# Routing of a two-layer trunk's expert layer, rebuilt block by block, and the last job and final norm in halves

### What is the reference?

```python
x = x + jnp.concatenate([lru_out, attn_out], axis=-1) @ w_out[l]
h2 = rmsnorm(x, norm_ffn[l])
...
logits = (t @ router_w).astype(jnp.float32)          # t = h2, 256 tokens, 8 experts
top_v, top_i = lax.top_k(logits, TOP_K)              # TOP_K = 2
top_w = jax.nn.softmax(top_v, axis=-1)
gates = jnp.sum(jax.nn.one_hot(top_i, N_EXPERTS) * top_w[..., None], axis=1)
for e in range(N_EXPERTS):                           # d_ff = 1792 for each expert
    out = out + gates[:, e:e + 1] * swiglu(t, wg[e], wu[e], wd[e])
...
return rmsnorm(x, norm_final)
```

### What was edited?

- Mixer's end: `rows_turn` transposes the raw residual rows of a block, the first block's between the last two chunks of the mixer's output product; the split follows straight from PSUM, without gain and row scale.
- Logits: GpSimd multiplies the router's weights by the gain, splits them and lays high and low side by side; tokens are on partitions, 16 small products for each block, the rows' scale goes only into the gap of the two best.
- Gather: the rows carry the gain (`norm_rows`), so the gathered rows are copied and split unscaled, four tiles at a time. GpSimd, not VectorE, subtracts the f16 part (`left`). The counts are f16 products. The gather starts on `sel` alone; `sel_low` follows.
- Order: chunk 1's split comes after the rows' cast and the selection, chunk 2's after the gather; the gate columns are computed there too.
- End: the last scatter, the sums and the final norm run by halves of 512 columns, with four stores.

```diff
                 pool.tensor_tensor(tb[:], tb[:], xc[:], ALU.mult).then_inc(gated_input_ready, 1)
                 if l == DEPTH - 1:
 
+                    pool.dma_start(rw, router_w[0].rearrange("(k p) e -> p k e", p=P)).then_inc(router_in, 16)
+                    pool.wait_ge(router_in, 16)
+                    step(pool.tensor_tensor(rw_scaled, rw, params[:, 24:32].unsqueeze(2).to_broadcast([P, KT, E]), ALU.mult))
+                    step(pool.tensor_copy(rw_parts[:, :, 0, :], rw_scaled))
+                    pool.tensor_tensor(rw_parts[:, :, 1, :], rw_scaled, rw_parts[:, :, 0, :].bitcast(F32),
+                                       ALU.subtract).then_inc(router_split, 1)
                     pool.wait_ge(lru_done, 2 * DEPTH)
-                    pool.dma_start(rw.rearrange("p (k e) -> p k e", k=KT), router_w[0].rearrange("(k p) e -> p k e", p=P)).then_inc(router_in, 16)
-                    pool.dma_start(grow, norm_final.partition_broadcast(P)).then_inc(gain_row_in, 16)
+                    pool.dma_start(gain_row[:], norm_ffn[l].partition_broadcast(P)).then_inc(ffn_gain_in, 16)
+                    pool.dma_start(grow, norm_final.partition_broadcast(P)).then_inc(final_gain_in, 16)
                     step(pool.memset(before, 1.0))
-                    pool.affine_select(out=before, in_=before, compare_op=ALU.is_gt, fill=0.0, base=0,
-                                       pattern=[[1, P]], channel_multiplier=-1)
-                    pool.memset(ones, 1.0)
+                    step(pool.affine_select(out=before, in_=before, compare_op=ALU.is_gt, fill=0.0, base=0,
+                                            pattern=[[1, P]], channel_multiplier=-1))
+                    pool.tensor_copy(before_h[:], before)
+                    pool.memset(ones_h[:], 1.0)
+                    pool.tensor_copy(ident_h[:], ident[:])
                     pool.iota(slot, pattern=[[1, P]], base=0, channel_multiplier=0,
                               allow_small_or_imprecise_dtypes=True).then_inc(constants_made, 1)
                 rms(2 * l + 1)
 
-            pool.wait_ge(block_normed, NB * 3 + 1)
-            pool.tensor_copy(ident_h[:], ident[:]).then_inc(constants_made, 1)
+            for b in range(NB):
+                pool.wait_ge(parts_made, b + 1)
+                pool.tensor_tensor(left[:, b, :], xn[:, b, :], xg[0][:, b, :], ALU.subtract).then_inc(part_subtracted, 1)
             rms(2 * DEPTH)
 
 
                     act.wait_ge(lru_done, 2 * l + k + 1)
                     act.activation(act_hi[:, 2 * k:2 * k + 2, :], ts[:, 2 * k:2 * k + 2, :], ACT.Copy).then_inc(lru_hi_made, 1)
                 f0 = EXPERT0 if l else FIRST["dense", 0]
-                for b in range(NB):
-                    hi(f0, b)
-                    act.wait_ge(mixer_added, NB * l + b + 1)
-                    square(b)
+                hi(f0, 0)
                 if l == 0:
+                    act.wait_ge(mixer_added, 1)
+                    square(0)
+                    hi(f0, 1)
+                    act.wait_ge(mixer_added, 2)
+                    square(1)
                     norm_split(1, 16)
                     dense(act_dense_ops(act, lambda s: nth(f0, DENSE_ORDER.index(("gu", s, 1))) + 1), lambda c: hi(f0, c))
-                else:
-                    act.wait_ge(router_in, 16)
-                    act.activation(rw_hi, rw, ACT.Copy).then_inc(router_hi_made, 1)
-
-                    for b in range(NB):
-                        act.wait_ge(block_normed, NB * 3 + b + 1)
-                        act.activation(xg[0][:, b, :], xn[:, b, :], ACT.Copy).then_inc(parts_made, 1)
-                    norm_split(3, 24)
-                    hi(EXPERT0, 2)
-                    act.wait_ge(gap_ready, 1)
-                    act.activation(tw[:, 0, :], dif[:], ACT.Tanh, scale=0.5).then_inc(top_weight_steps, 1)
-                    for b in range(NB):
-                        act.wait_ge(part_subtracted, b + 1)
-                        act.activation(xg[1][:, b, :], left[:, b, :], ACT.Copy, scale=LIFT).then_inc(parts_made, 1)
+
+            for b in range(NB):
+                act.wait_ge(mixer_added, NB + b + 1)
+                square(b)
...
+                    act.wait_ge(input_turned, 12 + 2 * b + j + 1)
+                    act.activation(act_hi[:, 4 * j:4 * j + 4, b * P:(b + 1) * P],
+                                   bank[2 * b + j][:].rearrange("p (k n) -> p k n", k=4), ACT.Copy).then_inc(input_hi_made, 1)
+            for b in range(NB):
+                act.wait_ge(block_normed, NB * 3 + b + 1)
+                act.activation(xg[0][:, b, :], xn[:, b, :], ACT.Copy).then_inc(parts_made, 1)
+            hi(EXPERT0, 1)
+            for b in range(NB):
+                act.wait_ge(part_subtracted, b + 1)
+                act.activation(xg[1][:, b, :], left[:, b, :], ACT.Copy, scale=LIFT).then_inc(parts_made, 1)
 
             def unit_ops(j):
                 return act_unit_ops(act, DENSE_U + UNITS * j, UNITS * j,
             def gathered(j):
 
                 act.wait_ge(gather_done, j + 1)
-                for kt in range(KT):
-                    ins = act.activation(act_hi[:, kt, 0:P], bank[kt // 4][:, (kt % 4) * P:(kt % 4 + 1) * P], ACT.Copy,
-                                         scale=params[:, 24 + kt:25 + kt])
-                    if kt % 4 == 3:
-                        ins.then_inc(gathered_hi_made, 1)
+                for k in range(2):
+                    act.activation(act_hi[:, 4 * k:4 * k + 4, 0:P], bank[k][:].rearrange("p (k n) -> p k n", k=4),
+                                   ACT.Copy).then_inc(gathered_hi_made, 1)
 
             def outputs(i):
 
                               lambda: None, lambda: matrix(i + 1))
 
             gathered(0)
-            job_start(unit_ops(0), lambda c: hi(EXPERT0, c) if c > 2 else None, lambda: None, lambda: None,
+            act.wait_ge(gap_ready, 1)
+            act.activation(tw[:, 0, :], dif[:], ACT.Tanh, scale=0.5).then_inc(top_weight_steps, 1)
+            job_start(unit_ops(0), lambda c: hi(EXPERT0, c) if c > 1 else None, lambda: None, lambda: None,
                       lambda: matrix(0))
             act.wait_ge(jobs_ready, 1)
             last = act.value_load(jobs[0:1, 0:1], min_val=E - 1, max_val=E - 1 + MORE)
...
                 lo(f0, 0)
                 dve.wait_ge(first_block_summed, 2 * l + 1)
                 add_sums(bk, 0, mixer_added)
-                norm(2 * l + 1, 0)
-                dve.wait_ge(used, first + MIX_CHUNKS)
-                add_sums(bk, 1, mixer_added)
-                lo(f0, 1)
-                norm(2 * l + 1, 1)
+                if l == 0:
+                    norm(1, 0)
+                    dve.wait_ge(used, first + MIX_CHUNKS)
+                    add_sums(bk, 1, mixer_added)
+                    lo(f0, 1)
+                    norm(1, 1)
                 if l == 0:
                     norm_split(1, 16)
                     dense(vec_dense_ops(dve), lambda c: lo(f0, c))
...
 
-            dve.wait_ge(router_hi_made, 1)
-            dve.tensor_tensor(rw_lo, rw, rw_hi.bitcast(F32), ALU.subtract).then_inc(router_split, 1)
-            for b in range(NB):
-                dve.wait_ge(parts_made, b + 1)
-                dve.tensor_tensor(left[:, b, :], xn[:, b, :], xg[0][:, b, :], ALU.subtract).then_inc(part_subtracted, 1)
-            norm_split(3, 24)
-            dve.wait_ge(logits_made, 1)
-            dve.tensor_copy(lgT[:], bank[6][0:E, 0:SEQ]).then_inc(logits_copied, 1)
-            dve.wait_ge(logits_made, 2)
-            step(dve.tensor_copy(lg, bank[7][:, 0:NB * E].rearrange("p (b e) -> p b e", b=NB)))
-            for b in range(NB):
-                ins = dve.max(top[:, b, :], lg[:, b, :])
-            step(ins)
-
-            dve.tensor_tensor(dif[:].unsqueeze(2), top[:, :, 0:1], top[:, :, 1:2], ALU.subtract).then_inc(gap_ready, 1)
+            def input_low(b):
+
+                for j in range(2):
+                    dve.wait_ge(input_hi_made, 12 + 2 * b + j + 1)
+                    a = act_hi[:, 4 * j:4 * j + 4, b * P:(b + 1) * P]
+                    dve.tensor_tensor(act_lo[:, 4 * j:4 * j + 4, b * P:(b + 1) * P],
+                                      bank[2 * b + j][:].rearrange("p (k n) -> p k n", k=4), a.bitcast(F32),
+                                      ALU.subtract).then_inc(input_lo_made, 1)
+
+            def norm_rows(b):
+
+                dve.wait_ge(rstd_ready, NB * 3 + b + 1)
+                dve.scalar_tensor_tensor(out=xn[:, b, :], in0=xs[:, b, :], scalar=rstd[:, b:b + 1], in1=gain_row[:],
+                                         op0=ALU.mult, op1=ALU.mult).then_inc(block_normed, 1)
+
+            def top_two(b):
+
+                dve.wait_ge(logits_made, b + 1)
+                step(dve.tensor_reduce(lg[:, b, :], bank[4 + b][:, 0:2 * E].rearrange("p (w e) -> p e w", w=2), AX, ALU.add))
+                return dve.max(top[:, b, :], lg[:, b, :])
+
+            input_low(0)
```

(170 more changed lines are left out.)

8 lines of the change are left out of this document (removed).

### Where does the old version spend its time?

How to read it: one execution, slowest core, us unless ns; L and a number is a source line. 1 busy time by engine, 2 the same in 40 slices (tenths; PEclk the granted TensorE clock), 3 DMA queues, 4 the chain that set the end, 5 groups by cost and what they waited for, 6 DMA issues and landing times.

```text
span 945.1 us, 14251 instructions
## 1 busy us (share of the span) xinstructions
PE 898.0 (95%) x5045; PEld 776.3 (82%) x5045; DVE 723.3 (77%) x884; ACT 593.3 (63%) x687; POOL 52.9 (6%) x80
## 2 busy tenths in 40 slices
PE   7998899999998998959999999999999999999995
PEld 6986799999997996747888888888888888888883
DVE  5777544454444686667999999999999999999985
ACT  7567444443333449456787786777867767778672
POOL 2132000000000105100000000000000000000000
PEclk9999999999999999978999999999999999999998
DMA  9508455555553442525999999999999999999961
GB/s 310 232 6 273 136 179 189 193 195 178 171 168 107 158 151 90 157 61 185 364 355 342 346 349 355 348 342 357 351 331 354 347 347 350 344 354 352 340 233 44
DMA packets 174226, 237.35 MB, mean 251 GB/s; under 512 B 9846, under 2 KB 149212, under 8 KB 174188
## 3 DMA queue, kind: packets, MB, share of 16 engines
q1 hardware_dynamic: 173868, 236.23, 74.4%
q0 software_dynamic: 176, 0.56, 0.2%
q10 hardware_dynamic: 144, 0.04, 0.0%
HBM read 235.75 MB, written 1.05 MB: 251 GB/s over the span
## 4 chain that ended last, share of the span: by engine, by line
PE 89%; DVE 4%; ACT 4%; issue 1%; POOL 1%; ACTq 0%; POOLq 0%; DVEq 0%
PE bank L1320 28%; PE bank L1322 27%; PE bank L1321 27%; PE bank L1666 2%; PE bank L1383 1%; PE bank L1677 1%; PE bank L1678 1%; ACT pr L795 1%; ACT xn L672 1%; DVE w_lo L918 1%; DVE xs L927 1%; POOL mean L608 0%; DVE xn L923 0%; ACT w_hi L668 0%; DVE act_lo L937 0%
## 5 line engine op out<-in xcount | busy, mean ns | idle before, releaser
L918 DVE TENSOR_TENSOR w_lo<-raw,w_hi 128x2048 fp32r<-128x2048 f32 (+3 forms) x224 | 507.2, 2270 | 128.2 <-ACT w_hi L668 127.8
L668 ACT ACTIVATE w_hi<-raw 128x2048 fp32r<-128x2048 f32 (+3 forms) x224 | 425.1, 1902 | 143.3 <-PE bank L1322 142.6
L1320 PE MATMUL bank<-w_hi,act_lo 128*128 128x512 f32 (+1 forms) x544 | 214.8, 395 | 11.9 <-DVE act_lo L1099 5.9
L1322 PE MATMUL bank<-w_hi,act_hi 128*128 128x512 f32 (+1 forms) x544 | 213.1, 392 | 0.0
L1321 PE MATMUL bank<-w_lo,act_hi 128*128 128x512 f32 (+1 forms) x544 | 213.0, 392 | 0.0
L1320 PE MATMUL bank<-act_hi,w_lo 128*128 128x256 f32 x480 | 137.2, 286 | 1.3 <-DVE act_lo L937 1.3
L1321 PE MATMUL bank<-act_lo,w_hi 128*128 128x256 f32 x480 | 136.6, 284 | 0.0
L1322 PE MATMUL bank<-act_hi,w_hi 128*128 128x256 f32 x480 | 136.5, 284 | 0.0
L1320 PE MATMUL bank<-w_hi,sm_lo 128*128 128x512 f32 (+1 forms) x336 | 135.7, 404 | 0.7 <-DVE w_lo L918 0.7
L1320 PEld LDWEIGHTS bank<-w_hi,act_lo 128*128 128x128 f32 x544 | 103.8, 191 | 35.1 <-issue 13.2
L1322 PE MATMUL bank<-w_hi,sm_hi 128*128 128x512 f32 (+1 forms) x336 | 130.8, 389 | 0.0
(11 more groups left out here) (220 smaller groups left out, 763.9 us busy)
## 6 DMA issues: line engine op xcount, KB each, us to landing
raw<-in_expert_w_gate SPq DMA_DIRECT2D x112, 512.0 KB, 5.3
raw<-in_expert_w_up SPq DMA_DIRECT2D x112, 512.0 KB, 6.7
raw<-in_expert_w_down SPq DMA_DIRECT2D x112, 512.0 KB, 5.6
raw<-in_dense_w_gate SPq DMA_DIRECT2D x22, 512.0 KB, 4.0
raw<-in_dense_w_up SPq DMA_DIRECT2D x22, 512.0 KB, 5.0
raw<-in_dense_w_down SPq DMA_DIRECT2D x22, 512.0 KB, 4.4
raw<-in_w_in SPq DMA_DIRECT2D x16, 512.0 KB, 6.7
raw<-in_w_out SPq DMA_DIRECT2D x16, 512.0 KB, 5.0
```

The source lines that it names most:

```text
L668: act.activation(w_hi[:, split_slot(first, c), 0:width], raw[:, raw_slot(first, c), 0:width], ACT.Copy).then_inc(hi_made, 1)
L918: dve.tensor_tensor(w_lo[:, s, 0:width], raw[:, raw_slot(first, c), 0:width], w_hi[:, s, 0:width].bitcast(F32), ALU.subtract).then_inc(lo_ ...
L1320: pe.matmul(o, a_l, b_h, start=start, stop=False, **k)
L1322: return pe.matmul(o, a_h, b_h, start=False, stop=stop, **k)
```

### How fast was the old version?

| | before |
|---|---|
| median of 3 runs | 945.56 us (945.20 to 946.16) |
| the profiled execution's own time | 947.16 us |
| its span | 945.1 us |
| TensorE busy | 898.0 us (95%) |
| VectorE busy | 723.3 us (77%) |
| ScalarE busy | 593.3 us (63%) |
| GpSimd busy | 52.9 us (6%) |
| mean DMA rate | 251 GB/s |

### What was expected?

Second half bound by TensorE, except routing, bound by a chain over four engines, and the end. Sum: 945.6 - 8.7 (first product earlier) + 2.0 (first job's wait) - 1.2 (end) = 937.7 us, range 934.5 to 941.5.

### What happened to the run time?

The kernel now needs 0.64% less time.

| | before | after |
|---|---|---|
| median | 945.78 us (945.20 to 946.16) | 939.55 us (938.66 to 941.06) |
| ratio after to before | | 0.9936, 95% interval 0.992 to 0.9952 |
| span of the profiled execution | 945.1 us | 939.3 us |
| TensorE busy | 898.0 us | 891.2 us |
| VectorE busy | 723.3 us | 718.2 us |

The account below looks back on a forecast made before the run.

Parts of the forecast that it names:

- From the last mixer sum to the counts: Routing, from the end of that sum to the counts: 14.2 us before, 8.2 left by estimate, a saving of 6.0.
- From the counts to the gather: Routing: 4.1 us before, 2.4 estimated with f16 counts, no gate columns between and a start on `sel` alone; saving 1.7.
- From the gather to the first product: Behind the gather, whose 3.61 us stay: the 2.5 us to the first expert product lose about 1.0 by wider copies.
- Given back in the first job: First expert job: late splits of chunks 1 and 2 bring VectorE late to chunk 3; TensorE waits about 2 us.
- The end: Kernel's end: sums (2.73 us) begin a half earlier, the last store is half as large; saving about 1.2 us.
- The way to the other side: Routing and first job: GpSimd delays the gather's second part, late splits starve the job; about 948 us, chance slower 0.04.

### Why was the prediction right in sign and size, and where its steps were off?

The changed kernel was forecast at 937.7 us, 7.9 us faster, within 934.5 to 941.5; it took 939.55 us against 945.78, ratio 0.9936 (0.992 to 0.9952), 6.2 us faster.

**The main cause.** Between the second layer's mixer and its first expert job one chain over four engines sets the time; TensorE has nothing else to do there. The change shortens this chain: from the start of the last mixer sum to the first expert product 25.71 us passed before and 18.04 after, 7.67 us less. Where they went is read from the two traces, counted from the start of that sum: block 1's transposes, which no longer need the norm, start at 1.51 us instead of 5.02; VectorE takes up the finished logits at 7.59 instead of 12.65; the counts start at 11.39 instead of 15.51, the gather at 12.94 instead of 19.63. One part was put back alone: with chunk 1's weight split in the middle of the routing again, the first product came 1.23 us later and the kernel took 940.78 us. The other 6.4 us (raw rows turned, logits with tokens on partitions, no gain and scale on the path, f16 counts, a gather that starts on `sel` alone, wider copies) were not run part by part, so how they divide among these is not shown. Ahead of this chain the change already has the first block's rows transposed between the last chunks of the mixer's output product; with them behind it, the second mixer sum came 1.39 us later and the kernel took 941.28 us.

**From the last mixer sum to the counts: 8.2 us forecast, 10.1 measured.** This is the step that failed. The forecast took the subtractions of `left` (the part of the rows that their f16 copy leaves out) off VectorE and counted them as free on GpSimd; its one worry was that VectorE would hold up GpSimd. It was the other way round. While GpSimd subtracted (2.12 and 2.13 us), VectorE's row norm took 3.07 us instead of 1.28 and its four comparisons of 128x8 took 2.52 us instead of 0.63. With both subtractions on VectorE, one in its wait for the second block's logits and one behind `sel`, these were 1.28 and 0.63 us again, though VectorE had 2.4 us more to do. From the end of the last mixer sum to the counts 7.6 us passed then, less than the 8.2 forecast; the gather started 2.51 us earlier, the first product came 1.92 us earlier, and the kernel took 937.27 us. The SBUF page of the Trainium skill, section "Who interferes with whom", says that issue order decides who blocks when VectorE and GpSimd want the shared port pair; the trace agrees for the norm, which began 0.13 us behind the subtraction and ended 1.08 us behind it, about its own 1.28 us. For the comparisons, the trace shows that the first began 0.23 us ahead of the second subtraction and the last ended just behind it, at 412.10 us against 411.94.

**From the counts to the gather: 2.4 us forecast, 1.55 measured** (412.36 to 413.91; 4.1 before). The estimate was too careful: the five f16 count products start within 0.1 us of each other, where the float32 ones took 2.3 us.

**From the gather to the first product: 1.0 us less forecast, 0.98 measured.** The gather itself still takes 3.61 us, at half clock in both kernels.

**Given back in the first job: 2.0 us forecast, 2.39 measured, and that near by luck.** The forecast had the right wait: VectorE reaches chunk 3 late. But TensorE waited 3.35 us for it, not 2, and the forecast left the clock as it was. Before, the job's first 14 products ran at half clock (0.43 us apart, where they are 0.23 apart at full clock), about 2.9 us lost; after, they ran at full clock, and eight or so behind the wait at half clock (0.58 granted over 4.1 us), about 1.7 us lost. The full clock ahead of the wait gained nothing by itself, as TensorE goes on when VectorE has chunk 3 ready: 11.79 us behind the first product in the changed kernel and 11.80 in that with the subtractions on VectorE. There 13 products at half clock stood ahead of a wait of 0.77 us and none behind it, and the first four chunks took 14.69 us instead of 16.24. In the kernel whose last scatter, sums and norm run by whole blocks again, with the first job unchanged, six stood ahead of a wait of 2.01 us and others behind it: 16.05 us. With chunk 2's high part written before the gathered rows are copied, as the kernel before did, VectorE started chunk 3 2.53 us sooner, TensorE had no wait (six products at half clock helped to fill it) and the first four chunks took 12.37 us; the kernel took 937.73 us. So most of the wait was made by ScalarE's order (a table load of 1.28 us and 1.90 us of copy, for which VectorE idled 2.44 us). VectorE's small operations alone were not the place to gain: with those moved behind the second unit, the wait at chunk 3 went and one of 2.04 us came up at chunk 6, and the kernel took 939.88 us.

**A term that was left out: +0.88 us.** The transposes of the first block's rows (1.04 us) lie between the mixer's last products, and move the second mixer sum back by nearly as much. Put behind the products, they cost 1.39 us more than that. The stretch from the fifth chunk to the last job's end, which the forecast left as it was, grew by 0.27 us; no run shows why.

**The end: 1.2 us less forecast, 1.26 measured.** With the last scatter, the sums, the norm and the stores by whole blocks again, the end took 13.60 us instead of 12.26, and the kernel 941.23 us.

**The sum.** In the traces 5.4 us of the 7.9 forecast were gained: the counts came 1.9 us later than forecast, 0.9 us were left out at the mixer's end, the first job gave back 0.4 us more and the later jobs 0.3, and the step from counts to gather was 0.9 us better. The median shows 6.2 us.

The way to the other side that the forecast named (GpSimd holding up the second half of the gather, a first job starved for 10 us or more) did not come: the gather's second half followed the first without a wait, and the wait in the first job was 3.35 us.

What changed the time ahead of the routing, by up to 3.0 us between profiled executions whose kernels hardly differ there, shows in the granted clock. In three stretches (10 to 20, 108 to 118 and 306 to 316 us) it was 0.83 or 1.00. The first mixer sum started at 392.36 to 393.50 us in the four executions with one stretch at 0.83, at 394.64 in that of the changed kernel with two, and at 395.05 to 395.35 in the three with all three, the kernel before among them. Why the clock fell in some executions and not in others stays open. Medians 1 to 2 us apart, whose intervals overlap (0.99 to 0.9947 with `left` on VectorE, 0.992 to 0.9952 for the changed kernel), are therefore weaker evidence here than the stretches of the traces. Of these, the routing's repeats: in the four kernels with an unchanged routing, 18.03 or 18.04 us from the last mixer sum to the first expert product. The first job's does not, as the clock changes it.

### What carries over to other kernels?

- Work taken off a busy engine isn't free where it goes. Look at what else runs in that time on both engines: here each 2.12 us on GpSimd cost VectorE 1.8 to 1.9 us on the critical path, while the same work on VectorE took 1.22 us, for one block in a gap that was there anyway.
- When a chain ahead of a saturated stage is shortened, check that what the stage needs next is ready by the new time. A wait that comes from idle time (a table load ahead of a copy) can be taken out by order; one that comes from the engine's load may only move, as it did here. Time saved ahead of such a wait, as by a faster clock, only makes it longer.
- Where executions differ by more than the parts of a change are worth, compare the stretches between fixed events in the traces, and run each part undone.

### What did the runs show of the hardware that was not expected?

- GpSimd's subtraction of 128x1024 float32 took 2.12 us where VectorE's took 1.22. The GPSIMD Engine Reference of the Trainium skill, section "Engine selection", gives about twice as slow for elementwise operations of two inputs; the trace comes near it, with a factor of 1.7.
- Even four tiny operations of VectorE (128x8, 0.63 us together) took 2.52 us beside it. They lost 1.89 us and the norm of 128x1024 lost 1.79: here the loss went with GpSimd's operation, not with the size of VectorE's.
- The clock at the start of the first job isn't fixed by the kernel's order alone. Behind the same gather and the same 18.03 or 18.04 us of routing, the profiled execution of the changed kernel began it at full clock, those of three experiments with six or so products at half clock.
- The clock can fall for a short time in one execution and not in another where the kernels are alike. From 306 to 316 us the kernel before, then that with chunk 2's high part early:

```profile
306.00:316.00 10.00, 8.03 (x37) 7.57 (x37) 6.23 (x10) 5.28 (x10) 0.00 (x0) 0.83 0.36 110
306.00:316.00 10.00, 8.72 (x50) 8.46 (x49) 6.72 (x10) 6.75 (x10) 0.00 (x0) 1.00 0.38 138
```

  (bounds us, length, busy us of TensorE, its weight loads, VectorE, ScalarE and GpSimd with counts, granted clock, DMA share, GB/s). In 22 further runs of the kernel before, the eight with a mean granted clock of 0.985 or more took 942.57 to 944.91 us, the others 945.43 to 947.22.
